# Hybrid decoder block on eight cores: raw and rounded weight tiles in two rings of buffers, gate projections moved forward, longer rounding and splitting leads

## The diff under test

- The 8 KB slots are taken apart. Raw tiles (in whose place the low part is formed) and rounded tiles take 4 KB buffers from two rings, so a rounded buffer is occupied only from rounding to multiplication. At first there are 12 buffers to load into and 8 to round into; from `v2` on 7 and 5, with 2 more to load into from `q0` on and 4 more in the scores' space from `gk3` to `ga0`; late 5 and 7 are added, at last 2 more to round into. ScalarE's rounding now waits for TensorE's multiplication of the rounded buffer's previous unit, which the load guarded before.
- `h3_hi` and `h3_lo` are laid out tile by tile, so that one half (1 buffer each) comes free after `v2`.
- The order of units: `gr1` ahead of `gk3`, `gb0` behind `ga1` and ahead of `x`; beside the values only `gb1` is left, one unit for each of four steps instead of two.
- The leads of rounding and splitting: `LATE_AHEAD` up to 8 instead of 5, `wa` to `in` 4 instead of 3, the end of the FFN 4 instead of 2.
- The keys `k0` are read from PSUM in two halves, so that the value tiles wait for less; the first wa1 unit goes ahead of the turn of the first GLA half.

```diff
--- before.py
+++ after.py
@@ -62,18 +62,15 @@
...
 UNIT = 1024
-EARLY_SLOTS = 6
-LATE_SLOTS = 12
-LAST_SLOTS = 14
-
 AHEAD = 3
-LATE_AHEAD = (2, 4, 5, 5, 5, 5, 5, 5)
+LATE_AHEAD = (2, 4, 5, 6, 7, 8, 8, 8)
 FFN_AHEAD = 4
-GLA_AHEAD = EARLY_SLOTS - 1
-
-
-
-WITH_VALUES = {c: [(f"gb{(c - 1) // 2}", (c - 1) % 2 * 2 + j) for j in range(2)] for c in range(1, 5)}
+MIDDLE_AHEAD = 4
+GLA_AHEAD = 5
+
+
+
+WITH_VALUES = {c: [("gb1", c - 1)] for c in range(1, 5)}
...
@@ -85,7 +82,7 @@
...
         add(name, 4)
-    for name, parts in (("gk0", 1), ("gk1", 1), ("gk2", 1), ("gr0", 4), ("gk3", 1), ("gr1", 4), ("ga0", 4), ("ga1", 4)):
+    for name, parts in (("gk0", 1), ("gk1", 1), ("gk2", 1), ("gr0", 4), ("gr1", 4), ("gk3", 1), ("ga0", 4), ("ga1", 4), ("gb0", 4)):
         add(name, parts)
...
@@ -119,44 +116,59 @@
...
-BORROWED = tuple(range(LAST_SLOTS, LAST_SLOTS + 4))
+BUFFER_KB = (*range(80, 128, 4), 16, 20, 24, 28, 48, 52, 56, 60, 64, 72, 140, 156, 172, 202,
+             160, 164, 168, 172, 176, 180, 36, 40, 44, 48, 196, 200, 68, 76)
+OWN_BUFFERS, BORROWED, HALF_BUFFERS, SCORE_BUFFERS = range(12), range(12, 20), range(20, 22), range(22, 26)
+LATE_BUFFERS, LATEST_BUFFERS = range(26, 38), range(38, 40)
+LANDINGS = 14
+ROUNDED_FIRST, ROUNDED_MID = 8, 5
 BORROWED_UNTIL = FIRST["v2"]
-LOADED_BY = (*range(LAST_SLOTS), 6, 7, 8, 9, 10, 11)
-SCORE_SLOTS = (18, 19)
-SCORES_FROM, SCORES_UNTIL = FIRST["gr1"], FIRST["ga0"] + 2
+HALF_FROM = FIRST["q0"]
+SCORES_FROM, SCORES_UNTIL = FIRST["gk3"], FIRST["ga1"]
 LATEST = LAST["gb1"] + 1
-def slot_plan():
-
-    free = {s: -1 for s in (*range(EARLY_SLOTS), *BORROWED)}
-    uses = {}
-    slot, use, before = [], [], []
+def buffer_plan():
+
+    free = {b: -1 for b in (*OWN_BUFFERS, *BORROWED)}
+    to_load = {*range(ROUNDED_FIRST, len(OWN_BUFFERS)), *BORROWED}
+    to_round = {*range(ROUNDED_FIRST)}
+    raw_of, whi_of, before_load, before_round = [], [], [], []
     for n in range(UNITS):
         if n == BORROWED_UNTIL:
-            for s in BORROWED:
-                del free[s]
+            to_load -= {*BORROWED}
+            to_load |= {*range(ROUNDED_MID, ROUNDED_FIRST)}
+            to_round -= {*range(ROUNDED_MID, ROUNDED_FIRST)}
+        if n == HALF_FROM:
+            free.update({b: LAST["v2"] for b in HALF_BUFFERS})
+            to_load |= {*HALF_BUFFERS}
         if n == SCORES_FROM:
-            free.update({s: 0 for s in SCORE_SLOTS})
+            free.update({b: 0 for b in SCORE_BUFFERS})
+            to_load |= {*SCORE_BUFFERS}
         if n == SCORES_UNTIL:
-            for s in SCORE_SLOTS:
-                del free[s]
+            to_load -= {*SCORE_BUFFERS}
         if n == LATE:
-            free.update({s: LATE - 1 for s in range(EARLY_SLOTS, LATE_SLOTS)})
+            free.update({b: LATE - 1 for b in LATE_BUFFERS})
+            to_load |= {*LATE_BUFFERS[:5]}
+            to_round |= {*LATE_BUFFERS[5:]}
         if n == LATEST:
-            free.update({s: LATEST - 1 for s in range(LATE_SLOTS, LAST_SLOTS)})
-        s = min(free, key=lambda q: (free[q], q))
-        slot.append(s)
-        before.append(free[s])
-        uses[LOADED_BY[s]] = uses.get(LOADED_BY[s], 0) + 1
-        use.append(uses[LOADED_BY[s]])
-        free[s] = n
-    return slot, use, before
-
-
-SLOT, USE, BEFORE = slot_plan()
-LAST_BORROWER = max(n for n in range(UNITS) if SLOT[n] in BORROWED)
-LAST_IN_SCORES = max(n for n in range(UNITS) if SLOT[n] in SCORE_SLOTS)
+            free.update({b: LATEST - 1 for b in LATEST_BUFFERS})
+            to_round |= {*LATEST_BUFFERS}
+        raw = min(to_load, key=lambda b: (free[b], b))
+        whi = min(to_round, key=lambda b: (free[b], b))
+        raw_of.append(raw)
+        whi_of.append(whi)
+        before_load.append(max(free[raw], n - LANDINGS))
+        before_round.append(free[whi])
+        free[raw] = free[whi] = n
+    return raw_of, whi_of, before_load, before_round
+
+
+RAW, WHI, BEFORE_LOAD, BEFORE_ROUND = buffer_plan()
+LAST_BORROWER = max(n for n in range(UNITS) if {RAW[n], WHI[n]} & {*BORROWED})
+LAST_IN_SCORES = max(n for n in range(UNITS) if RAW[n] in SCORE_BUFFERS)
+FIRST_LATE_LOADS = {RAW.index(b) for b in LATE_BUFFERS[:5]}
+FIRST_LATE_ROUNDS = {WHI.index(b) for b in LATE_BUFFERS[5:]}
...
@@ -212,15 +224,11 @@
...
         ht_lo = sb("ht_lo", 32, [P, KC, S], F32R)
-        h3_hi = sb("h3_hi", 64, [P, KC, SUB], F32R)
-        h3_lo = sb("h3_lo", 72, [P, KC, SUB], F32R)
-
-        raw_kb = [80 + 8 * s for s in range(EARLY_SLOTS)] + [160, 168, 176, 36, 44, 196, 64, 72, 16, 24, 48, 56]
-        whi_kb = [kb + 4 for kb in raw_kb] + [156, 202]
-        raw_kb += [140, 172]
-        raw = [sb(f"raw{s}", kb, [P, UNIT]) for s, kb in enumerate(raw_kb)]
-        wlo = [sb(f"wlo{s}", kb, [P, UNIT], F32R) for s, kb in enumerate(raw_kb)]
-        whi = [sb(f"whi{s}", kb, [P, UNIT], F32R) for s, kb in enumerate(whi_kb)]
+        h3_hi = sb("h3_hi", 64, [P, 2, KC, P], F32R)
+        h3_lo = sb("h3_lo", 72, [P, 2, KC, P], F32R)
+
+        raw = [sb(f"raw{b}", kb, [P, UNIT]) for b, kb in enumerate(BUFFER_KB)]
+        rounded_or_low = [sb(f"wbuf{b}", kb, [P, UNIT], F32R) for b, kb in enumerate(BUFFER_KB)]
...
@@ -344,7 +352,7 @@
...
-        loaded = [sem(f"loaded{s}") for s in range(LAST_SLOTS)]
+        loaded = [sem(f"loaded{s}") for s in range(LANDINGS)]
         rounded, split, multiplied = (sem(n) for n in ("rounded", "split", "multiplied"))
...
@@ -407,27 +415,26 @@
...
-            s = SLOT[n]
-            return (whi[s][:, :].rearrange("p (k m) -> p k m", k=parts),
-                    wlo[s][:, :].rearrange("p (k m) -> p k m", k=parts))
+            return (rounded_or_low[WHI[n]][:, :].rearrange("p (k m) -> p k m", k=parts),
+                    rounded_or_low[RAW[n]][:, :].rearrange("p (k m) -> p k m", k=parts))
...
-                if BEFORE[n] >= 0:
-                    sp.wait_ge(multiplied, BEFORE[n] + 1)
-                if SLOT[n] in SCORE_SLOTS:
+                if BEFORE_LOAD[n] >= 0:
+                    sp.wait_ge(multiplied, BEFORE_LOAD[n] + 1)
+                if RAW[n] in SCORE_BUFFERS:
...
                     sp.wait_ge(z_done, HEADS)
-                if EARLY_SLOTS <= SLOT[n] < LATE_SLOTS and USE[n] == 1:
+                if n in FIRST_LATE_LOADS:
...
                 src = xblk[PLAN[n][1]] if PLAN[n][0] == "x" else wstream[W_INDEX[n]]
-                sp.dma_start(raw[SLOT[n]][:, :], src).then_inc(loaded[LOADED_BY[SLOT[n]]], 16)
+                sp.dma_start(raw[RAW[n]][:, :], src).then_inc(loaded[n % LANDINGS], 16)
...
@@ -560,7 +567,7 @@
...
                 for j in range(4):
-                    token_unit(name, j, bank(b), h3_hi[:, :, P:SUB], h3_lo[:, :, P:SUB])
+                    token_unit(name, j, bank(b), h3_hi[:, 1, :, :], h3_lo[:, 1, :, :])
...
@@ -623,13 +630,13 @@
...
             def residue_hi(k, first, width):
-                return h3_hi[:, k, first:first + width]
+                return h3_hi[:, :, k, :]
             def residue_lo(k, first, width):
-                return h3_lo[:, k, first:first + width]
+                return h3_lo[:, :, k, :]
             def residue_tiles(t_hi):
-                return lambda k, t: t_hi[:, k, t * P:(t + 1) * P]
+                return lambda k, t: t_hi[:, t, k, :]
...
@@ -645,7 +652,7 @@
...
                                 at = h * SUB
-                                mm = pe.matmul(flat[:, at:at + SUB], a[:, kk, h * HD:(h + 1) * HD], x[:, k, :],
+                                mm = pe.matmul(flat[:, at:at + SUB], a[:, kk, h * HD:(h + 1) * HD], x[:, :, k, :],
                                                start=(k == 0 and x is h3_hi and a is w_hi and at % HALF == 0),
...
@@ -790,7 +797,7 @@
...
-            values("v0", [(3 + t, k_read, 3) for t in range(NEAR_T)],
+            values("v0", [(3 + t, k_read, 3 if t < 2 else 4) for t in range(NEAR_T)],
                    lambda k, t: ht_hi[:, k, NEAR0 + t * P:NEAR0 + (t + 1) * P],
...
@@ -887,13 +894,15 @@
...
             pe.wait_ge(z_read, HEADS)
-            gate_and_scores("gr0", 0, {2: (2, 0), 3: (2, 1)})
-            gla_keys(3, decayed(2, 0, (2, 3)))
-            gate_and_scores("gr1", 1, {2: (3, 0), 3: (3, 1)})
+            own("gr0", 0)
+            own("gr1", 1)
+            gla_keys(3, decayed(2, 0))
             pe.wait_ge(gk_read, 3)
-            gate_and_scores("ga0", 2, {0: (3, 2), 1: (3, 3)})
-            own("ga1", 3)
+            gate_and_scores("ga0", 2, {1: (3, 0), 3: (3, 1)})
+            gate_and_scores("ga1", 3, {1: (3, 2), 3: (3, 3)})
+            pe.wait_ge(gate_r_ready, 1)
+            own("gb0", 0)
...
@@ -936,8 +945,8 @@
...
-                        pe.wait_ge(gate_r_ready, int(name[2]) + 1)
-                    token_unit(name, j, bank(int(name[2])), h3_hi[:, :, P:SUB], h3_lo[:, :, P:SUB])
+                        pe.wait_ge(gate_r_ready, 2)
+                    token_unit(name, j, bank(1), h3_hi[:, 1, :, :], h3_lo[:, 1, :, :])
...
@@ -949,8 +958,8 @@
...
```

(81 more changed lines are left out.)

## What the kernel has to compute

```python
D_MODEL = 1024; SEQ = 1024; ATTN_GROUPS = ((128, 1), (512, 4), (2048, 16))   # window, dilation
GLA_HEADS = 4; GLA_KEY_DIM = 128; GLA_VAL_DIM = 256; GLA_GATE_RANK = 16; FFN_HIDDEN = 2816

def reference(x, norm1_g, w_in, w_gate_lr, b_gate, gla_norm_g, w_branch_a, w_branch_b,
              w_out, norm2_g, w_ffn_in, w_ffn_down, norm_f_g):
...
        h = rmsnorm(x, norm1_g[layer])
        proj = h @ w_in[layer]
        aq, ak, av, gq, gk, gv, gr, glr, ga, gb = jnp.split(proj, IN_SPLIT_POINTS, axis=-1)
...
        attn_out = dilated_attention_mixer(aq, ak, av).astype(x.dtype)
        log_a = jax.nn.log_sigmoid((glr @ w_gate_lr[layer] + b_gate[layer]).astype(jnp.float32))
...
        o_gla = gla_chunked(gq, gk, gv, log_a)        # gated linear attention, causal
        o_gla = rmsnorm(o_gla, gla_norm_g[layer])
        o_gla = o_gla * jax.nn.silu(gr)
...
        mix = (jax.nn.sigmoid(ga) * (attn_out @ w_branch_a[layer])
               + jax.nn.sigmoid(gb) * (gla_out @ w_branch_b[layer]))
        x = x + mix @ w_out[layer]
        h2 = rmsnorm(x, norm2_g[layer])
        g, u = jnp.split(h2 @ w_ffn_in[layer], 2, axis=-1)
        x = x + (jax.nn.silu(g) * u) @ w_ffn_down[layer]
    return rmsnorm(x, norm_f_g)
```

## Baseline

| what | value |
| --- | --- |
| median of 3 runs (lowest, highest) | 454.52 us (454.48, 456.35) |
| the profiled execution's own time | 453.98 us |
| its span on the slowest core (core 4), range of the cores | 452.0 us (446.4 to 452.0) |
| TensorE matmul busy | 425.0 us, 94% |
| VectorE busy, of that the splits of 170 units | 334.5 us, 203.0 us |
| ScalarE busy, of that the roundings of 170 units | 286.7 us, 172.2 us |
| one split, one rounding | 1,232 ns, 1,055 ns |
| read from HBM | 102.90 MB, 229 GB/s over the span |

### One profiled run, no edit

The page is one execution under the profiler, slowest core; times in us unless marked ns, Lnnn a source line. Parts: engine busy times, 40 slices in busy tenths (PEclk is TensorE's granted clock), DMA queues, the critical chain, the costliest instruction groups (busy, mean ns, idle before and its releaser), DMA issues.

```text
span 452.0 us, 5800 instructions; the slowest of 8 cores (446.4 to 452.0 us)
## 1 busy us (share of the span) xinstructions
PE 425.0 (94%) x2248; PEld 351.6 (78%) x2248; DVE 334.5 (74%) x448; ACT 286.7 (63%) x403; POOL 20.0 (4%) x36
## 2 busy tenths in 40 slices
PE   1999999999989999999999999999998999999993
PEld 1987878886968778888887798898776788887762
DVE  2747779684659487887965577754999999977884
ACT  4557567758714286385736657546858977766773
POOL 1100000000100000210120002000000000000000
PEclk9999999999999999999999999999999999999998
DMA  6999969966611120214536999989999999999951
GB/s 179 327 335 339 323 210 297 319 227 175 207 52 48 53 94 13 64 48 146 180 91 189 298 313 331 329 276 288 298 319 327 293 333 330 336 306 335 335 176 47
DMA packets 29371, 103.81 MB, mean 230 GB/s; under 512 B 3616, under 2 KB 3744, under 8 KB 29344
## 3 DMA queue, kind: packets, MB, share of 16 engines
q1 hardware_dynamic: 27504, 97.66, 68.0%
q10 hardware_dynamic: 1152, 4.19, 2.9%
q0 software_dynamic: 688, 1.58, 1.3%
HBM read 102.90 MB, written 0.52 MB: 229 GB/s over the span
## 4 chain that ended last, share of the span: by engine, by line
PE 67%; DVE 16%; DMA 7%; ACT 7%; issue 1%; SPq 0%; ACTq 0%; DVEq 0%
PE ps L602 14%; DVE wlo L1363 10%; PE ps L912 8%; DMA raw<-wstream 7%; PE ps L556 6%; PE ps L558 6%; PE ps L557 6%; PE ps L579 4%; PE ps L581 4%; PE ps L580 4%; PE ps L648 3%; ACT whi L1034 3%; PE ps L925 2%; PE ps L1001 1%; PE ps L1003 1%
## 5 line engine op out<-in xcount | busy, mean ns | idle before, releaser
L1363 DVE TENSOR_TENSOR wlo<-raw,whi 128x1024 fp32r<-128x1024 f32 x170 | 203.0, 1232 | 39.7 <-ACT whi L1034 39.0
L1034 ACT ACTIVATE whi<-raw 128x1024 fp32r<-128x1024 f32 x170 | 172.2, 1055 | 43.3 <-DMA raw<-wstream 40.4
L556 PE MATMUL ps<-wlo,h_hi 128*128 128x512 f32 x168 | 67.7, 403 | 4.7 <-DVE wlo L1363 4.6
L557 PE MATMUL ps<-whi,h_hi 128*128 128x512 f32 x168 | 65.6, 390 | 0.0
L558 PE MATMUL ps<-whi,h_lo 128*128 128x512 f32 x168 | 65.6, 390 | 0.0
L556 PEld LDWEIGHTS ps<-wlo,h_hi 128*128 128x128 f32 x168 | 31.5, 188 | 15.3 <-DVE wlo L1363 8.0
L602 PE MATMUL ps<-ht_lo,whi 128*128 128x512 f32 (+3 forms) x128 | 37.5, 374 | 0.5 <-DVE ht_lo L1396 0.5
L558 PEld LDWEIGHTS ps<-whi,h_lo 128*128 128x128 f32 x168 | 31.5, 188 | 6.9
L557 PEld LDWEIGHTS ps<-whi,h_hi 128*128 128x128 f32 x168 | 31.6, 188 | 5.7
L602 PE MATMUL ps<-ht_hi,whi 128*128 128x512 f32 (+3 forms) x128 | 35.2, 356 | 0.0
L602 PE MATMUL ps<-ht_hi,wlo 128*128 128x512 f32 (+3 forms) x128 | 35.2, 356 | 0.0
(11 more groups left out here) (259 smaller groups left out, 758.9 us busy)
## 6 DMA issues: line engine op xcount, KB each, us to landing
raw<-wstream SPq DMA_DIRECT2D x162, 512.0 KB, 9.2
xt_raw<-xt SPq DMA_DIRECT2D x8, 512.0 KB, 12.7
x_all<-xtok ACTq DMA_DIRECT2D x8, 512.0 KB, 5.6
raw<-xblk SPq DMA_DIRECT2D x8, 512.0 KB, 9.3
x_raw<-x3t SPq DMA_DIRECT2D x4, 256.0 KB, 8.6
x_sub<-xtok SPq DMA_DIRECT2D x2, 512.0 KB, 17.8
x<-xtok SPq DMA_DIRECT2D x1, 512.0 KB, 10.8
gain_sb<-gain SPq DMA_DIRECT2D x1, 512.0 KB, 11.1
```

What stands on the lines that cost most here:

```text
L556: pe.matmul(dst, x_hi[:, k, :], w_lo[:, kk, :], start=first, stop=False)
L557: pe.matmul(dst, x_hi[:, k, :], w_hi[:, kk, :], start=False, stop=False)
L1034: act.activation(whi[SLOT[u]][:, :], raw[SLOT[u]][:, :], ACT.Copy).then_inc(rounded, 1)
L1363: dve.tensor_tensor(wlo[s][:, :], raw[s][:, :], whi[s][:, :].bitcast(F32), ALU.subtract)\
```

## Expected

The prediction took TensorE as the limit almost everywhere, leaving only its gaps to win: 2.0 + 1.0 + 0.5 = 3.5 us, so 454.5 - 3.5 = 451.0 us, range 447.8 to 454.6 us.

## On the chip

Slower: a run takes 0.81% more time than it did.

The changed kernel is slower: 457.55 us (456.26 to 475.40, median of 10 runs) beside 454.44 us, a ratio of 1.0081 with a 95% interval of 1.0048 to 1.0113. The forecast was 451.0 us. One of its ten executions, at 475.40 us, was disturbed; the medians in this document include such executions, and the ratios leave them out.

The account below looks back on a forecast made before the run.

Parts of the forecast that it names:

- The step that failed: At 220 to 240 us: more load buffers and the second branch gate's earlier first half move loads there; no size given.
- The start of scores times x: Where the scores times x begin: 0.5 us won, a tenth of the waits for splits.
- The term on the leads: Branch and output matrices, 320 to 350 us: longer leads split three more units beforehand, covering both TensorE gaps, 2.0 us.
- The end: At the end, 19.18 us of loads then four splits of 4.54 us: tiles in hand win an estimated 1.0 us.
- The strongest other way: In the middle, five rounded buffers make ScalarE's rounding wait for TensorE, opening four or so gaps; about 457.9 us; slower 0.11.

## Review

### Why the prediction was wrong

The forecast was 451.0 us, faster by 0.8%; the change made the kernel slower by 0.8% (457.55 us, ratio 1.0081). A unit is one 512 KB tile of weights, numbered in the order of the stream. The experiments named here were run later, beside executions of the kernel before that took 453.48 or 453.18 us, and their ratios are to these.

- **The main cause.** The load queue stood still, and the tiles behind the stop came late. A small load, the linear gain, is issued behind the last unit of gate `ga0`, and waits until the last linear keys are multiplied. Before the change those keys were unit 47 in the stream, and the buffers of the next load were waiting for unit 50 anyway, so the wait cost nothing. The change moved the keys to unit 51, and its deeper ring would have let the following eight loads start once units 43 to 50 were multiplied. The old wait now held all of them, for 27.6 us. On the slowest core the DMA engines moved 1 GB/s from 220 to 240 us, the first tile behind the stop took 6.89 us to land, TensorE waited 2.49 us for it and then ran at half clock for about 3 us. With only that load moved behind the first x tile the kernel took 453.54 us, 0.9995 of the kernel before (0.9974 to 1.0015): the loss of 0.8% was gone. The kernel before, with only its queue held to a later unit, took 460.07 us, 1.0143 (1.0108 to 1.0178).
- **The step that failed.** The prediction said that more load buffers and the earlier gate units move loads into the idle stretch from 220 to 240 us. The loads there fell instead, from a mean DMA share over the cores of 0.30 to 0.10. The argument counted buffers and never asked which wait the queue's program meets between those loads. The line with the wait is not in the diff. It stands behind the last unit of `ga0`, which stays unit 55, and names the last unit of `gk3`, which the diff moves from 47 to 51. Even with the queue freed the share from 220 to 240 us was 0.24, below the 0.30 of before: the deeper ring had taken those loads earlier, with a share of 0.87 instead of 0.46 from 200 to 225 us. In no run with the new order did the loads fill that stretch.
- **The start of scores times x.** The forecast took 0.5 us for the waits for splits there, where TensorE had gaps of 0.52 and 0.73 us. They became 1.88 and 0.80 us. This is a second cause, and it stays when the queue is freed (1.88 and 0.63 us): of the gate `gb0` moved there, the last unit but one is split behind the last head's scores, and the last is rounded behind these scores and two sigmoids, in the fixed order of VectorE and ScalarE. With the queue freed and these tiles treated ahead of that work, TensorE was busy 30.00 of 30 us at full clock on the mean core, and the kernel took 449.25 us, 0.9921 (0.9896 to 0.9946).
- **A third cause, not in the sum.** The sigmoid of the second branch gate's second half was moved from step 6 of the values to step 4, where it and the three roundings behind it stand ahead of `ah_hi`, the scores tile that TensorE needs next. ScalarE waited 8.67 us there, and TensorE 1.44 us behind it. With it put back alone the kernel took 455.17 us, 1.0039 (1.0026 to 1.0051). It costs this only together with the longer leads: with the old leads and the sigmoid left at step 4, TensorE's waits at this place shrink to 0.18 us, as there no rounding stands between the sigmoid and `ah_hi`.
- **The term on the leads was right, and too big.** The forecast gave 2.0 us for gaps that VectorE left in the branch and output matrices. TensorE's busy time from 340 to 420 us, which holds the end of these matrices and most of the FFN, rose by 1.11 us in the mean of the cores (78.26 to 79.37), and the split waits of 0.41 and 0.95 us at 325 and 348 us are gone. A part of the 2.0 us was counted as splits and was not: in the two windows that it was read from, 0.28 and 0.22 us were waits for `mix` and `x2g`. With the old leads put back alone this busy time was 1.27 us less again, 0.44 us came back from 300 to 340 us, and the ratio was 1.0107 (1.0060 to 1.0154), so the leads did not cause the loss.
- **The end.** 1.0 us was forecast. From the rounding of the last waited-for tile to the end of the span it took 17.1 us before (434.86 to 452.0) and 15.2 us after (440.75 to 455.9), about 2 us less, and the four splits of 4.54 us are no longer in the chain. The loads still are: 15.07 us of them stand ahead of that rounding, and on two cores that get there earlier TensorE now waits 1.28 and 2.22 us for `hidden` behind them. No run isolates this.
- **A gain that was not in the sum.** From 120 to 200 us TensorE's busy time rose by 1.33 us in the mean of the cores. In the chain of the kernel before the read of `k0` takes 2.83 us at 130.75 us and TensorE waits for it; read in two halves, it is not in the chain of the changed kernel. No run isolates this either.
- **The strongest other way was named with the wrong mechanism.** It said that ScalarE's rounding waits for TensorE in a ring of five buffers, at 457.9 us. The time came within half a microsecond, which is luck: it came by another road. On the two slowest cores of the changed kernel no rounding waits for a multiplication, and on the other six these waits are 0.5 to 1.6 us in the whole span. In the fastest kernel of all, with the three placements mended, they are 4.8 to 6.3 us, and TensorE is still full from 240 to 270 us. One new gap, 1.14 us at 216 us, might be put down to it. But ScalarE's idle time ahead of that gap is a wait for TensorE's scores, and the roundings then follow ScalarE's own work on the decays in program order, without an idle moment. With the keys moved behind `gr1`, short gate units stand where the long keys gave cover; this explanation is argued from the order and not tested. The busy time from 200 to 225 us is 23.74 us in all six kernels that keep the new order, beside 24.99 before; mending this gap wasn't tried.

The leads and the deeper ring do pay once nothing stands in their way: with the three placements mended (the linear gain's load, the last gate tiles and the sigmoid), and ring, order and leads as the change has them, the kernel took 447.34 us, 0.9883 of the kernel before (0.9839 to 0.9927). The change spent that gain on waits that it had itself turned on.

### What to carry to other kernels

When the order of a stream or the depth of its buffers changes, look for every wait that names a position in the stream, in the queue's program first: a wait that cost nothing, as a buffer wait behind it was stricter, becomes the strictest one once the ring is deeper or its unit is moved back, and one small load then holds all the big ones behind it. Put such a load where the ring already guarantees its condition. Where short units replace a long one in the order, read for each engine what stands between their preparation and the one before, since the same other work now has less cover.

### What the runs showed of the hardware

TensorE's clock can fall to half behind gaps that are short: on the slowest core of the changed kernel, after the gap of 2.49 us, matmuls started every 0.43 us instead of 0.23 us until 253 us, and with the queue freed the slowest core had a mean clock of 0.77 from 255 to 270 us, with two gaps of 1.88 and 0.63 us. The length of the gap alone doesn't decide it. With the queue freed another core kept the full clock through gaps of 1.88 and 0.81 us, and in the changed kernel one core did so through 1.07, 1.89 and 0.81 us. Before the change, gaps of 0.52 and 0.73 us at this place left it at full speed on all eight cores. The mean clock from 240 to 270 us was 1.00, 0.92, 0.93 and 1.00 in the kernel before, the changed one, the one with the queue freed, and the one with the gate tiles first as well. The Trainium skill, TensorE: Matmul & The Clock Gate, section "What's actually happening", says that the gate knows two states, 1.2 and 2.4 GHz; the starts at 0.43 and 0.23 us agree with it.

A queue that is let go after a long stop doesn't catch up at once: from 225 to 255 us the median time from issue to landing of a weight tile was 10.0 us on the slowest core of the changed kernel, where eight loads were issued within 5.80 us, beside 4.9 us before. The Trainium skill, DMA: Bandwidth & Descriptors, section "Rules for kernel authors", advises to issue a transfer early and to wait on it late; here 27.6 us of early issue were lost to a wait ahead of another load.
